# A backbone layer on eight cores: projection begun with the scale alone, the shift's constants added afterwards

## The chip, the cores and the metric

The kernel runs on 8 NeuronCores of one Trainium2 chip, two dies of four cores. Every core works on its own tokens (one sample of 1024 tokens and two prompts of 256) with the same weights; the cores exchange nothing. The metric is the device time of the slowest core in microseconds. A core has five engines with instruction streams of their own: PE (TensorE, the matmuls), DVE (VectorE), ACT (ScalarE), POOL (GpSimd) and SP, which here only issues DMAs. Streams run in program order and wait for each other through semaphores.

## The reference

One layer. For each group of tokens x and its conditioning vector c:

```python
shift1, scale1, gate1, shift2, scale2, gate2 = split(silu(c) @ w_ada + b_ada, 6)
h = rmsnorm(x, n1) * (1 + scale1) + shift1
xf, q, k, v = split(h @ w_in, [256, 768, 768, 768])
q, k = rmsnorm(q, qg), rmsnorm(k, kg)        # per head half of 64
q, k = rope(q), rope(k)                      # sample tokens only
o = diff_attention(q, k_all, v_all)          # 6 heads
x = x + gate1 * (concat(fft2(xf).real, o) @ w_out)
h2 = rmsnorm(x, n2) * (1 + scale2) + shift2
x = x + gate2 * conv_glu(h2)
```

New keys and values of the prompts are outputs too. The model width is 1024. As h is linear in the shift, h @ w_in is (rmsnorm(x) * (1 + scale1)) @ w_in plus a constant shift1 @ w_in for each output column.

## The kernel before

All activations are held transposed: features on the 128 partitions, tokens along a row. The 1536 tokens of a core are three blocks of 512: blocks 0 and 1 are the sample, block 2 ("the third block") the prompts. The code sets the order of the first norm by `n1_blocks = (2, 0, 1)`: the third block of x, then the first, then the second.

*Start.* SP issues the third block of x in four chunks on its queue; POOL issues, on one queue and in this order, the first block of x, four chunks of w_ada for the scale (L1386), four for the shift (L1388), a half slice of w_in (L1389), the RoPE table, another half slice, the second block of x (L1393) and two half slices more. The weights are cast to bfloat16 by the DMA. Three slices of w_in (L1381) go out when two blocks are normalised, since they land where x stood. ACT squares the chunks of x (L880), PE sums them over the partitions (L477), ACT makes the reciprocal root by Ln and Exp (L884, L886), DVE multiplies x by it (L1114). PE multiplies w_ada with the conditioning (L469), DVE adds the bias (L1100). With scale and shift there, DVE (L1124) and ACT (L897) write h in bfloat16, eight tiles of 128 features a block.

*Projection.* A unit (m, b) is output chunk m of 128 columns for block b: eight matmuls of 512 columns (L510) into one of four PSUM banks. m = 0 and 1 are the Fourier heads, 2 to 7 queries, 8 to 13 keys. A query or key unit goes down a chain: ACT squares it (L925), PE takes the mean over each half (L519), ACT does Ln and Exp (L932, L934), DVE scales it (L1160) which frees the bank; for the sample, POOL casts it (L1412) and multiplies it by the cosine (L1417), PE rotates it (L526, in bank 5), DVE multiplies by the sine (L1171) and adds (L1174). All four streams follow one list of 42 units, `order`. At step t, PE does unit t, the mean of unit t - 1 and the rotation of unit t - 3; the other engines follow suit. Twelve value groups (8 matmuls of 256 columns, L610, and 8 of 512, L612, for 128 tokens each; evicted by ACT, L940 or L945, and DVE) hang at the end of the steps in `T_V`, and the Fourier work at fixed steps. The norm of the second block is spread over steps 5 to 11.

*Behind it* come the attention (its first matmul is L707), the output projection and the feed-forward part. The names in the rows: `arena` is the one SBUF tensor in which nearly all tiles lie, `ps_all` is PSUM.

## Time and profile before

| what | us |
|---|---|
| median of 3 runs (764.45 to 766.28) | 765.88 |
| span of the profiled execution, slowest of 8 cores | 765.2 |
| spans of the 8 cores | 760.0 to 765.2 |
| PE busy in the span | 691.3 |
| DVE, ACT, POOL busy | 382.6, 357.0, 128.5 |

The profile is one execution; its page names the span, from the first to the last instruction, and no other time for it. "Busy" leaves out waiting and, for POOL, the issuing of DMAs. PE's times are those of pipelined matmuls, with modelled ends. "PEclk" is the granted clock as a share of 2.4 GHz; it is either 1.2 or 2.4 at any moment, so that a number between tells the shares. A DMA share of about 1 means that the 16 DMA engines are full. An instruction's "idle before" is followed by what released it.

### The profile page before, as it was taken

The numbers are of one execution on the slowest core, as the hardware profiler recorded it, in microseconds if no ns is written. First come the engines' busy times: TensorE is split into PE (matmuls) and PEld (weight loads), VectorE is DVE, ScalarE is ACT, GpSimd is POOL, SyncE is SP. The second block draws the span as 40 slices with busy tenths as digits, with TensorE's granted clock in tenths as the row PEclk, the third lists the DMA queues.
The fourth block names the chain that finished last, engine by engine and source line by source line (L and its number), as shares of the span: only waits on it lengthen the run. The fifth ranks groups of instructions, "written<-read, shape, count | busy, mean of one in ns | idle before, by whom it ended". The sixth has DMA issues, their size and how long they took to land.

```text
span 765.2 us, 13221 instructions; the slowest of 8 cores (760.0 to 765.2 us)
## 1 busy us (share of the span) xinstructions
PE 691.3 (90%) x4522; PEld 343.6 (45%) x4522; DVE 382.6 (50%) x682; ACT 357.0 (47%) x466; POOL 128.5 (17%) x178
## 2 busy tenths in 40 slices
PE   1339799999798998999799999999999999999998
PEld 0124354454465665555444444444444444444443
DVE  0342836566357767444676755555555555211111
ACT  2327546556888899888825533333233333000000
POOL 6001225356222213010013001110011000000000
PEclk9859999999989999999999999999999999999999
DMA  8999813812595619600009903322333122311111
GB/s 236 158 203 211 171 44 60 202 48 92 88 157 93 111 27 177 128 3 1 1 2 159 158 1 55 51 38 52 55 56 56 34 43 39 82 66 55 53 59 55
DMA packets 29600, 64.64 MB, mean 84 GB/s; under 512 B 5344, under 2 KB 12896, under 8 KB 28384
## 3 DMA queue, kind: packets, MB, share of 16 engines
q0 software_dynamic: 20640, 50.34, 37.2%
q1 hardware_dynamic: 8896, 13.46, 5.2%
q8 instruction: 39, 0.64, 0.4%
q14 instruction: 25, 0.20, 0.1%
HBM read 93.15 MB, written 9.44 MB: 134 GB/s over the span
## 4 chain that ended last, share of the span: by engine, by line
PE 75%; DVE 9%; DMA 5%; issue 5%; ACT 4%; POOL 1%; DVEq 0%; another core or an unknown queue 0%; ACTq 0%; POOLq 0%
PE ps_all L864 15%; PE ps_all L815 14%; PE ps_all L826 14%; PE ps_all L510 8%; PE ps_all L728 7%; DMA arena<-w_ada 5%; PE ps_all L707 4%; PE ps_all L612 3%; ACT arena L1018 2%; PE ps_all L775 2%; PE ps_all L668 2%; DVE arena L1290 2%; PE ps_all L610 1%; DVE arena L1238 1%; PE ps_all L519 1%
## 5 line engine op out<-in xcount | busy, mean ns | idle before, releaser
L1018 ACT ACTIVATE arena<-ps_all 128x1024 bf16<-128x1024 f32 x156 | 151.2, 1026 | 20.1 <-PE ps_all L708 19.5
L864 PE MATMUL ps_all<-arena 128*128 128x512 bf16 x528 | 114.1, 379 | 0.0
L826 PE MATMUL ps_all<-arena 128*128 128x512 bf16 x504 | 112.4, 379 | 0.8 <-DVE arena L1361 0.8
L815 PE MATMUL ps_all<-arena 128*128 128x512 bf16 x504 | 112.4, 379 | 0.7 <-DVE arena L1303 0.7
L728 PE MATMUL ps_all<-arena 128*128 128x129 bf16 x1248 | 97.3, 223 | 2.7 <-issue 1.4
L728 PEld LDWEIGHTS ps_all<-arena 128*128 128x128 bf16 x1248 | 72.2, 98 | 35.3 <-issue 34.5
L510 PE MATMUL ps_all<-arena 128*128 128x512 bf16 x336 | 82.6, 391 | 5.1 <-DVE arena L1124 3.8
L864 PEld LDWEIGHTS ps_all<-arena 128*128 128x128 bf16 x528 | 51.6, 98 | 62.4 <-issue 0.3
L826 PEld LDWEIGHTS ps_all<-arena 128*128 128x128 bf16 x504 | 49.3, 98 | 60.5 <-issue 1.2
L815 PEld LDWEIGHTS ps_all<-arena 128*128 128x128 bf16 x504 | 49.3, 98 | 60.4 <-issue 1.2
L1071 ACT ACTIVATE arena<-arena 128x1536 f32<-128x1536 f32 (+1 forms) x22 | 31.3, 1424 | 84.4 <-DVE arena L1364 75.6
L707 PE MATMUL ps_all<-arena 64*128 64x512 bf16 (+1 forms) x168 | 60.9, 374 | 6.8 <-ACT arena L1018 5.6
L1375 DVE SCALAR_TENSOR_TENSOR arena<-ps_all,mods,arena 128x512 f32<-128x512 f32 x24 | 18.0, 751 | 93.6 <-PE ps_all L864 93.6
L708 PE MATMUL ps_all<-arena 64*128 64x512 bf16 (+1 forms) x168 | 61.4, 377 | 0.0
L1368 DVE TENSOR_TENSOR arena<-arena,ps_all 128x512 bf16<-128x512 f32 x63 | 39.6, 683 | 37.2 <-ACT arena L1071 37.2
L1357 DVE SCALAR_TENSOR_TENSOR arena<-ps_all,vec,arena 128x1023 f32<-128x1023 f32 x22 | 28.2, 1282 | 58.6 <-ACT arena L1068 55.9
L510 PEld LDWEIGHTS ps_all<-arena 128*128 128x128 bf16 x336 | 33.2, 100 | 46.1 <-issue 11.8
L1063 ACT ACTIVATE arena<-ps_all,vec 128x1024 f32<-128x1024 f32 x22 | 26.5, 1203 | 48.5 <-PE ps_all L815 48.5
L1160 DVE SCALAR_TENSOR_TENSOR arena<-ps_all,vec,arena 128x512 f32<-128x512 f32 (+1 forms) x36 | 26.9, 748 | 29.0 <-ACT arena L934 27.5
L1481 POOL DMA_DIRECT2D arena<-w_gate x19 | 10.4, 547 | 161.8 <-PE ps_all L826 153.4
L925 ACT ACTIVATE arena<-ps_all 128x512 bf16<-128x512 f32 x36 | 21.5, 597 | 33.6 <-PE ps_all L510 33.1
L1475 POOL TENSOR_TENSOR arena<-arena 128x512 f32<-128x512 f32 x18 | 19.0, 1056 | 106.2 <-DVE arena L1238 106.2
(155 smaller groups left out, 802.0 us busy)
## 6 DMA issues: line engine op xcount, KB each, us to landing
arena<-w_ada POOLq DMA_DIRECT2D x24, 512.0 KB, 8.2
arena<-xT POOLq DMA_DIRECT2D x3, 2048.0 KB, 12.3
yT<-arena SPq DMA_DIRECT2D x24, 256.0 KB, 2.1
arena<-w_gate POOLq DMA_DIRECT2D x22, 256.0 KB, 3.9
arena<-w_up POOLq DMA_DIRECT2D x22, 256.0 KB, 4.6
arena<-w_down POOLq DMA_DIRECT2D x8, 704.0 KB, 7.9
arena<-xT POOLq DMA_DIRECT2D x8, 512.0 KB, 34.6
arena<-w_in POOLq DMA_DIRECT2D x3, 1024.0 KB, 36.9
```

Of the source, the lines that this page charges most:

```text
L510: ins = h.matmul(bank(pj_banks[u % 4]), win_slots[g][:, k, mc * 128:(mc + 1) * 128], hT[:, k, b * 512:(b + 1) * 512], start=(k == 0), stop ...
L707: h.matmul(bank(pr[0], n, c0), kt[0:64, :], q[0:64, :], start=True, stop=True)
L708: ins = h.matmul(bank(pr[1], n, c0), kt[64:128, :], q[64:128, :], start=True, stop=True)
L728: ins = h.matmul(o_region(r), E[:, r // 4, qb * 128:(qb + 1) * 128], v_tile(g, ti, qb), start=first and r % 3 == 0, stop=last, skip_group_ ...
L815: ins = h.matmul(bank(ffn_bank(f, b)), wg(f)[:, k, :], hT[:, k, b * 512:(b + 1) * 512], start=(k == 0), stop=(k == 7))
L826: ins = h.matmul(bank(ffn_bank(f, 3 + b)), wu(f)[:, k, :], hT[:, k, b * 512:(b + 1) * 512], start=(k == 0), stop=(k == 7))
L864: ins = h.matmul(bank(down_bank(j)), wd[d_][:, f, :], uT[:, f, b * 512:(b + 1) * 512], start=(f == 0), stop=(f == NFC - 1))
L1018: h.activation(out=E.rearrange("p c n -> p (c n)"), in_=ps_all[:, pr[0] * 512: pr[0] * 512 + 1024], func=AF.Exp, scale=0.125).then_inc(e_o ...
L1071: h.activation(out=t1[:, 0:cols], in_=t1[:, 0:cols], func=AF.Silu).then_inc(si_ok, 1)
L1160: h.scalar_tensor_tensor(out=dst, in0=src_, scalar=gcol, in1=ln_r[v % 2], op0=ALU.mult, op1=ALU.mult).then_inc(qn_ok, 1)
L1357: h.scalar_tensor_tensor(out=t1[:, 1:1024], in0=gs[:, 0:1023], scalar=w0, in1=t1[:, 1:1024], op0=ALU.mult, op1=ALU.add).then_inc(cv_ok, 1)
L1368: h.tensor_tensor(out=uT[:, f, b * 512:(b + 1) * 512], in0=t1[:, b * 512:(b + 1) * 512], in1=bank(ffn_bank(f, 3 + b)), op=ALU.mult).then_i ...
```

## The change

The scale alone (not the shift) is needed for a first form of h. With it, twelve units (`early`) are projected for the third and the first block; ACT copies each to SBUF in float32 (`raw`). When the shift's weights are in, PE multiplies the shift with the columns of w_in of those units (48 matmuls of two columns), and the constants are added to the raw units: POOL adds them to eight query units (`backlog`), DVE to the four Fourier units. h of both blocks is then written again with the shift, and the projection goes on with chunks 6 to 11 of the two blocks. The query units of the backlog run down their chain later, in six steps of values and two of the second block; POOL squares them.

The first block is handled otherwise: DVE multiplies x, the reciprocal root and the scale in one instruction for six tiles, and POOL normalises x itself meanwhile.

Transfers: on POOL's queue the scale's w_ada comes first, then two half slices of w_in, the first block of x, a half slice, the shift's w_ada, and the rest. The second block of x comes last but one, behind the normalisation of both others, as its place is used before; its norm stands in steps 25 to 29. The DFT tables are issued later on SP. Six of the value groups are steps of their own (24 to 29).

What stands in PE's row at the start, before (L477 sums of squares, L469 conditioning, L510 units, L519 means):

```order
L477 MATMUL ps_all<-arena,cbf 128x512 x16
L469 MATMUL ps_all<-sT,arena 128x2 x128
L510 MATMUL ps_all<-arena 128x512 x16
L519 MATMUL ps_all<-arena,cbf 128x512
L510 MATMUL ps_all<-arena 128x512 x8
L519 MATMUL ps_all<-arena,cbf 128x512
```

And after (L497 sums of squares, L489 conditioning, L526 units, L551 the constants, L560 means):

```order
L497 MATMUL ps_all<-arena,cbf 128x512 x8
L489 MATMUL ps_all<-sT,arena 128x2 x64
L526 MATMUL ps_all<-arena 128x512 x32
L497 MATMUL ps_all<-arena,cbf 128x512 x8
L526 MATMUL ps_all<-arena 128x512 x48
L489 MATMUL ps_all<-sT,arena 128x2 x16
L526 MATMUL ps_all<-arena 128x512 x8
L489 MATMUL ps_all<-sT,arena 128x2 x16
L526 MATMUL ps_all<-arena 128x512 x8
L489 MATMUL ps_all<-sT,arena 128x2 x32
L551 MATMUL ps_all<-shb,arena 128x2 x48
L526 MATMUL ps_all<-arena 128x512 x16
```

Twelve units and the sums of the first block moved between the two halves of the conditioning, and the chain's means begin after all of it.

POOL's row from the last early transfers on, before (L1412 and L1417 are the cast and the cosine):

```order
L1394 DMA arena<-w_in 128x8x256
L1395 DMA arena<-w_in 128x8x256
L1381 DMA arena<-w_in 128x4096 x3
L1412 CAST arena<-arena 128x512
L1417 TENSOR_TENSOR arena<-arena 128x512
```

And after (L1497 normalises x, L1474 and L1478 are transfers of w_in and x, L1510 adds the constants, L1529 and L1534 are the cast and the cosine):

```order
L1474 DMA arena<-w_in 128x8x256 x2
L1497 TENSOR_TENSOR arena<-arena 128x512 x8
L1474 DMA arena<-w_in 128x4096
L1474 DMA arena<-w_in 128x8x256
L1478 DMA arena<-xT 128x1024 x4
L1474 DMA arena<-w_in 128x8x256
L1510 TENSOR_SCALAR arena<-arena,bqc 128x512 x8
L1529 CAST arena<-arena 128x512
L1534 TENSOR_TENSOR arena<-arena 128x512
```

Sixteen operations and four more transfers now stand ahead of the first cast.

DVE's row where the second block is normalised, after (L1165 multiplies two tiles by the reciprocal root, L1184 writes h, L1274 evicts values, L1249 scales a unit of the backlog):

```order
L1165 TENSOR_TENSOR arena<-arena 128x1024
L1184 TENSOR_SCALAR arena<-arena,G,mods 128x512
L1165 TENSOR_TENSOR arena<-arena 128x1024
L1184 TENSOR_SCALAR arena<-arena,G,mods 128x512
L1274 COPY arena<-ps_all 128x512
L1249 SCALAR_TENSOR_TENSOR arena<-arena,vec 128x512
L1165 TENSOR_TENSOR arena<-arena 128x1024 x2
L1184 TENSOR_SCALAR arena<-arena,G,mods 128x512
```

Before, the first part of it reads:

```order
L1114 TENSOR_TENSOR arena<-arena 128x1024
L1124 TENSOR_SCALAR arena<-arena,G,mods 128x512 x2
L1160 SCALAR_TENSOR_TENSOR arena<-ps_all,vec,arena 128x512
L1114 TENSOR_TENSOR arena<-arena 128x1024
L1124 TENSOR_SCALAR arena<-arena,G,mods 128x512 x2
```

The four multiplies went from four steps into two; five of the eight products went to ACT.

The core of the diff:

```diff
+        raw = {u_: carve(R0 + o_, [128, 512]) for u_, o_ in raw_off.items()}
...
-        order = [(m, b) for m in (2, 3, 0, 1, 4, 5, 6, 7) for b in (2, 0)] + [
-            (0, 1), (1, 1), (2, 1), (3, 1), (4, 1), (8, 2), (5, 1), (6, 1), (9, 2), (7, 1), (8, 0), (8, 1), (10, 2), (9, 0), (9, 1),
...
+        early = [(2, 2), (3, 2), (0, 2), (1, 2), (2, 0), (3, 0), (0, 0), (1, 0), (4, 2), (5, 2), (4, 0), (5, 0)]
+        backlog = [(2, 2), (3, 2), (4, 2), (5, 2), (2, 0), (3, 0), (4, 0), (5, 0)]
+        NE0 = len(early)
+        steps = [(u, None) for u in early]
+        steps += [((m, b), (m, b)) for m in range(6, 12) for b in (2, 0)]
+        steps += [(None, u) for u in backlog[0:6]]
+        steps += [((0, 1), backlog[6]), ((1, 1), backlog[7])]
+        steps += [((m, 1), (m, 1)) for m in range(2, 12)]
+        steps += [(u, u) for u in ((12, 0), (12, 1), (13, 0), (13, 1), (12, 2), (13, 2))]
...
-        h_dve = [(0, 2, 3, 5, 6), (0, 2, 3, 5, 6), tuple(range(8))]
-        h_act = [(1, 4, 7), (1, 4, 7), ()]
+        h_block = (2, 0, 2, 0, 1)
+        h_dve = [(0, 2, 3, 5, 6), (0, 1, 2, 3, 4, 5), (0, 2, 4, 6), (0, 2, 4, 6), (0, 3, 6)]
+        h_act = [(1, 4, 7), (6, 7), (1, 3, 5, 7), (1, 3, 5, 7), (1, 2, 4, 5, 7)]
...
-        sq1_at = [(2, 0, 5), (2, 1, 6), (2, 2, 7), (2, 3, 7)]
-        rstd1_at = {8: 2}
-        xn1_at = {8: (2, 0, 1), 9: (2, 1, 2), 10: (2, 2, 3), 11: (2, 3, 4)}
+        sq1_at = [(2, 0, 25), (2, 1, 26), (2, 2, 27), (2, 3, 27)]
+        rstd1_at = {28: 2}
+        xn1_at = {28: (2, 0, 2), 29: (2, 2, 4)}
+        h1_at = {29: (0, 4)}
...
-        T_V = (16, 17, 18, 23, 25, 27, 30, 32, 34, 36, 39, 42)
+        T_V = (24, 25, 26, 27, 28, 29, 32, 33, 39, 41, 43, 46)
...
+            for p in range(4):
+                project(p)
+            for q in range(4):
+                sumsq1(1, q)
+            for p in range(4, NE0):
+                project(p)
+                if p == 9:
+                    ada_part(0, wa0[4], d_wa[4], 7)
+                if p == 10:
+                    ada_part(1, wa0[5], d_wa[5], 7)
+            ada_part(2, wa0[6], d_wa[6], 7)
+            ada_part(3, wa0[7], d_wa[7], 7)
+            h.wait_ge(shb_ok, 1)
+            for m in range(6):
+                for k in range(8):
+                    ins = h.matmul(bank(6, 2, 16 + 2 * m), win_slots[m // 4][:, k, (m % 4) * 128:(m % 4 + 1) * 128], shb[:, k, :],
+                                   start=(k == 0), stop=(k == 7))
+            ins.then_inc(bq_mm, 1)
...
                     h.wait_ge(v_eva, n)
-                    h.wait_ge(v_evd, n)
...
+                if n > 0:
+                    h.wait_ge(v_evd, n)
...
+            def keep_raw(p):
+                h.wait_ge(pj_mm, p + 1)
+                h.activation(out=raw[order[p]], in_=bank(pj_banks[p % 4]), func=AF.Copy).then_inc(raw_ok, 1)
+
+            for q in range(4):
+                square_x(0, q)
+            rstd_of(0)
+            h.wait_ge(s_G, 1)
+            h_on_act(0, 0, 4)
+            for p in range(4):
+                keep_raw(p)
+                square_x(1, p)
+            rstd_of(1)
+            h_on_act(1, 0, 4)
...
+            for p in range(4, NE0):
+                keep_raw(p)
+            h.wait_ge(ada_ev, 2)
+            h.wait_ge(pj_mm, pj_no[(5, 2)] + 1)
+            h_on_act(2, 0, 4)
+            h.wait_ge(pj_mm, NE0)
+            h_on_act(3, 0, 4)
...
+                        elif i == 1:
+                            h.scalar_tensor_tensor(out=hk, in0=x[b][:, k, :], scalar=G1[:, k, cnd:cnd + 1], in1=rstd1[1],
+                                                   op0=ALU.mult, op1=ALU.mult).then_inc(h_d, 1)
...
+            for m, b in ((0, 2), (1, 2), (0, 0), (1, 0)):
+                dst = xp[:, m, :] if b == 2 else xe[:, m, :]
...
+                h.tensor_scalar(out=dst, in0=raw[(m, b)], scalar1=bqc[:, m, cnd:cnd + 1], scalar2=None, op0=ALU.add).then_inc(xe_ok, 1)
...
+            h.wait_ge(rs1_ok, 2)
+            for k in (6, 7, 0, 1, 2, 3, 4, 5):
+                if k < 6:
+                    h.wait_ge(h_d, h_count(h_dve, 1, k))
+                h.tensor_tensor(out=x[0][:, k, :], in0=x[0][:, k, :], in1=rstd1[1], op=ALU.mult).then_inc(xnp_ok, 1)
+
+            h.wait_ge(h_d, h_count(h_dve, 3, 7))
+            h.wait_ge(h_a, h_count(h_act, 3, 7))
+            load_win(4, 0, 512, d_win[4])
+            load_win(3, 256, 512, d_win[3])
+            load_x(1)
+            load_win(3, 0, 256, d_win3a)
+
+            h.wait_ge(bq_ok, 1)
+            h.wait_ge(raw_ok, NE0)
+            for m, b in backlog:
+                cnd = 0 if b < 2 else 1
+                h.tensor_scalar(out=raw[(m, b)], in0=raw[(m, b)], scalar1=bqc[:, m, cnd:cnd + 1], scalar2=None, op0=ALU.add).then_inc(rawb_ok, 1)
...
+            def square_raw(c):
...
+                h.tensor_tensor(out=sq_r[v % 2], in0=raw[c], in1=raw[c], op=ALU.mult).then_inc(sqp_ok, 1)
```

## Rows read from the trace of the kernel before

**Rows 1.** Stages: start:end, length, busy us PE, PEld, DVE, ACT, POOL; PEclk, DMA, GB/s.

```profile
30.00:52.00 22.00, 3.84 (x115) 3.41 (x112) 13.13 (x22) 4.44 (x8) 0.00 (x0) 0.57 1.07 182
52.00:58.00 6.00, 5.89 (x17) 2.29 (x18) 1.56 (x6) 1.69 (x3) 1.61 (x3) 0.59 1.14 241
58.00:97.40 39.40, 33.38 (x147) 14.15 (x146) 22.02 (x31) 27.57 (x45) 10.16 (x10) 0.96 0.94 182
97.40:195.00 97.60, 94.82 (x508) 47.77 (x506) 58.50 (x87) 52.83 (x99) 46.28 (x51) 1.00 0.35 87
```

**Rows 2.** Chain that ended last, in time: start, us, what.

```profile
7.46 40.16 DMA arena<-w_ada
...
52.11 5.97 PE ps_all L510 x16
...
58.30 1.73 PE ps_all L510 x8
```

**Rows 3.** First half slice of w_in: issue (ns), start, time to landing.

```profile
L1389 POOL DMA_DIRECT2D arena<-w_in x1: 902/902/902, 8.0 to 8.0; - x1
...
DMA to landing us min/median/max: 43.8/43.8/43.8
```

**Rows 4.** Timeline, 10 to 64 us: start, us, engine, line, operation [idle before].

```profile
10.85 1.06 ACT L880 ACTIVATE arena<-arena 128x1024 bf16<-128x1024 f32 x1 [5.81 <-DMA arena<-xT]
...
21.03 1.06 ACT L880 ACTIVATE arena<-arena 128x1024 bf16<-128x1024 f32 x1 [2.91 <-DMA arena<-xT]
...
24.12 0.63 ACT L886 ACTIVATE arena<-arena 128x512 f32<-128x512 f32 x1
...
31.80 9.17 DVE L1114 TENSOR_TENSOR arena<-arena 128x1024 f32<-128x1024 f32 x8
...
34.87 0.57 PE L469 MATMUL ps_all<-sT,arena 128*128 128x2 bf16 x16 [2.43 <-DMA arena<-w_ada]
...
48.75 4.34 ACT L897 ACTIVATE arena<-arena,mods,G 128x512 bf16<-128x512 f32 x6 [17.46 <-DVE mods L1100]
...
48.78 4.65 DVE L1124 TENSOR_SCALAR arena<-arena,G,mods 128x512 bf16<-128x512 f32 x10 [0.18 <-DVE mods L1100]
...
54.05 1.61 POOL L1381 DMA_DIRECT2D arena<-w_in  x3 [39.92 <-DVE arena L1124]
...
58.18 0.60 ACT L925 ACTIVATE arena<-ps_all 128x512 bf16<-128x512 f32 x1 [1.80 <-PE ps_all L510]
...
60.19 0.75 DVE L1160 SCALAR_TENSOR_TENSOR arena<-ps_all,vec,arena 128x512 bf16<-128x512 f32 x1 [6.43 <-ACT arena L934]
...
63.06 0.61 POOL L1412 CAST arena<-arena 128x512 bf16<-128x512 f32 x1 [7.40 <-DVE arena L1160]
...
63.64 1.26 POOL L1417 TENSOR_TENSOR arena<-arena 128x512 f32<-128x512 f32 x1
```

**Rows 5.** Timeline, VectorE and POOL, 143 to 155 us.

```profile
143.91 0.81 POOL L1425 CAST arena<-arena 128x768 bf16<-128x768 f32 x1
...
152.39 1.27 POOL L1417 TENSOR_TENSOR arena<-arena 128x512 f32<-128x512 f32 x1
...
153.02 1.19 DVE L1174 TENSOR_TENSOR arena<-arena 128x512 bf16<-128x512 f32 x1
...
153.61 1.29 POOL L1425 CAST arena<-arena 128x768 bf16<-128x768 f32 x1
```

**Rows 6.** Timeline around the end of a value group, 100 us.

```profile
99.97 1.89 PE L510 MATMUL ps_all<-arena 128*128 128x512 bf16 x8
...
100.23 0.38 ACT L945 ACTIVATE arena<-ps_all 128x256 f32<-128x256 f32 x1 [1.02 <-PE ps_all L612]
```

**Rows 7.** A wait of TensorE (timeline), and the stretch behind it (stages).

```profile
91.72 0.59 PE L526 MATMUL ps_all<-arena,cbf 128*128 128x512 bf16 x1 [3.04 <-POOL arena L1412]
...
92.00:95.00 3.00, 3.00 (x9) 1.17 (x9) 2.05 (x3) 0.17 (x1) 0.87 (x2) 0.59 0.34 87
```

**Rows 8.** Timeline, first score matmul of the attention.

```profile
194.93 0.39 PE L707 MATMUL ps_all<-arena 64*128 64x512 bf16 x1
```

More of the change, by code:

```diff
@@ new lines, in build_nc @@
+        steps += [((m, b), (m, b)) for m in range(6, 12) for b in (2, 0)]
[3 more added lines that the diff above has]
+        steps += [(u, u) for u in ((12, 0), (12, 1), (13, 0), (13, 1), (12, 2), (13, 2))]
+        T_ALL = len(steps)
+        order = [u for u, c in steps if u is not None]
+        chain = [c for u, c in steps if c is not None]
+        ropes = [c for c in chain if c[1] < 2]
@@ L254, in is_rope, with chained, sq_no @@
+        NU = len(order)
+        pj_at = [sum(1 for u, c in steps[:t] if u is not None) for t in range(T_ALL)]
+        pj_no = {u: i for i, u in enumerate(order)}
+        qk_no = {c: i for i, c in enumerate(chain)}
+        rope_no = {c: i for i, c in enumerate(ropes)}
+        def chained(t):
+            return steps[t][1] if 0 <= t < T_ALL else None
         def is_rope(t):
-            return is_qk(t) and order[t][1] < 2
+            return chained(t) is not None and chained(t)[1] < 2
+        def sq_no(c):
+            return sum(1 for e in chain[:qk_no[c]] if (e in backlog) == (c in backlog))
@@ L472, in sumsq1 @@
             def sumsq1(i, q):
-                if i == 2:
-                    h.wait_ge(ada_ev, 2)
+                if i == 2 and q == 0:
+                    h.wait_ge(qn_ok, qk_no[order[pj_no[(0, 1)] - 1]] + 1)
                 h.wait_ge(sq1_ok, 4 * i + q + 1)
                 for k in (2 * q, 2 * q + 1):
-                    ins = h.matmul(bank(ss1_bank(i)), ones_bf, sq1[:, k, :], start=(k == 0), stop=(k == 7))
+                    ins = h.matmul(bank(ss1_bank(i)), ones_bf, sq1[:, k, :] if i < 2 else sq1b[:, k % 4, :], start=(k == 0), stop=(k == 7))
@@ L636, in pe_program @@
                     fourier_prompt(2 * (t - T_PR) + 1)
-                if t < NU and t in T_V:
+                if t in T_V and not v_alone(t):
                     values(T_V.index(t))
@@ L1138, in dve_program @@
-            h.wait_ge(ada_mm, 8)
-            h.memset(V_own[:, :, :, 128:129], 1.0).then_inc(s_ones, 1)
-            def normalised(u):
-                m, b = order[u]
-                v, w = qk_no[u], rope_no[u]
-                src_ = bank(pj_banks[u % 4])
+            h.tensor_copy(out=shb[:], in_=mods[:, 0, :, :]).then_inc(shb_ok, 1)
+            h.wait_ge(pj_mm, pj_no[(5, 2)] + 1)
+            for q in range(4):
+                h_on_dve(2, q)
+            h.wait_ge(xnp_ok, 8)
+            h.wait_ge(pj_mm, NE0)
@@ L1379, in pool_program, with load_win @@
         def pool_program(h):
[L1380 to L1386 removed]
+            def load_win(g, c0, c1, landed):
+                h.dma_start(out=win_slots[g][:, :, c0:c1], in_=w_in[g][:, :, c0:c1]).then_inc(landed, 16)
```

416 lines of the change are left out of this document (222 added, 194 removed).

## The prediction

> **What bounds the kernel now.** I read the stage table first [rows 1]. From 30 to 52 us TensorE is busy 3.8 of 22 us while the DMA engines are full (share 1.07): the kernel waits for weights. From 58 to 195 us TensorE is busy 33.4 + 94.8 = 128.2 us of 137, so there TensorE itself is the bound, with 6.0 us idle up to 97.4 and 2.8 us after. The chain of waits says which transfer ends the first wait [rows 2]: w_ada until 47.6 us, then the normalised activations, then the first projection at 52.1 us, whose first 16 matmuls take 5.97 us; later eight take 1.73. The first 16 run partly at the lower of the clock's two levels, 1.2 GHz (granted 0.59 over 52 to 58). The w_ada that ends that wait is the shift; the scale was complete at 34.9 us [rows 4]. So some 13 us of that wait are the shift's, and the change goes for them.
>
> **The change, in order of time.** I place the new marks in the old profile's clock.
>
> *Transfers.* One block of x costs 6.8 us of queue: six chunks of two queues land between 10.85 and 21.03 us [rows 4], 1.7 us a chunk. A half slice of w_in costs 51.8 - 47.6 = 4.2 us [rows 2, 3]. The scale no longer has the first block ahead of it: 34.9 - 6.8 = 28.1. Then half slice 32.3, half slice 36.5, first block of x 43.3, half slice 47.5, shift 47.5 + (47.6 - 34.9) = 60.2.
>
> *First four units.* The third block's 1/rms is there at 24.75 us as before [rows 4]; its four multiplies (9.17/8 = 1.15 each), the scale and the products are done by 32.3. Four units take 5.97 + 2 x 1.73 = 9.4 us, to 41.7. Nothing ends later for that: the next four wait for the first block.
>
> *First block.* Landing to 1/rms is 24.75 - 21.03 = 3.7 us [rows 4], so 47.0. Then VectorE does six products with both tensors in SBUF, while POOL multiplies the same block in eight pieces. Alone six cost 6 x 0.75 = 4.5 us (the nearest row, with one input in PSUM [rows 4]). But [rows 5] show a VectorE add of two SBUF tensors that began at 153.02 beside a POOL multiply and ended at 154.21, 0.55 us after POOL's 153.66; POOL's next cast, at 153.61, ended 0.69 us after that add, 1.29 long where one alone takes 0.81. They took turns. In turns a pair is 0.55 + (1.26 - 0.12) = 1.69, and six products take 0.75 + 5 x 1.69 = 9.2 us: 56.2. The ends are 51.5 and 56.2; I take 56.2, as its rows are the same sort of instruction pair. The Trainium skill (SBUF — State Buffer, "Who interferes with whom") speaks against the change here: a VectorE instruction with two SBUF inputs and a GpSimd instruction that reads SBUF exclude each other, and the later one blocks fully. By it the mark is 56.2; if it held only for the plain two-tensor form, 51.5; no row shows the scalar form with both inputs in SBUF.
>
> *Rest of the early units.* The fifth ends three matmuls after the last product, 3 x 0.37 = 1.1: 57.3. Seven units follow, 12.1 us, and four shift quarters of 0.57 [rows 4], 2.3. The clock will be low after the pause from 41.7. Before, such a start cost between 1.2 us (low for some 2.5 us after the restart at 91.72 [rows 7]) and 2.5 us (5.97 against 3.46 [rows 2]); I take 1.8. The early part ends at E = 73.5. The shift landed 13 us earlier: it has stopped being the bound.
>
> *Two blocks with the shift.* ScalarE does four products of 0.72 (4.34/6 [rows 4]) for each block, after 0.4 for the eviction: 6.2 us, then a square of 0.6 and its matmul. The fifteenth unit starts at E + 7.0 = 80.5. In that time TensorE does two units and the 48 tiny bias matmuls, which cost nothing beside the products (1.7 us, at 16 in 0.57).
>
> *What is then left for TensorE.* The old loop from 58 us held 128.2 us of busy time, of which 1.2 was low clock. Twelve units less: 128.2 - 1.2 - 12 x 1.73 = 106.2.
>
> *New waits after 80.5.* (a) POOL: the seven DMA issues wait for both blocks (E + 6.2 = 79.7), five of 0.54 and two of 0.90 [rows 3, 4], 84.2; then eight constant adds. No row shows that operation on POOL. The nearest are the cast, 0.61, and the two-tensor multiply, 1.26 [rows 4]; I take 0.61, being one-input: 4.9 us, 89.1, and the first cast 89.7. TensorE needs that cast for its first rotation at 80.5 + 3 x 1.73 + 3 x 0.22 = 86.4, and everything later stands behind it: 3.3 us, up to 8.5 by 1.26, none if the adds were free. Before, that same wait once cost 3.04 us [rows 7]. (b) Six value groups stand alone. Each waits for the last eviction, 0.26 + 0.38 after its end [rows 6], and covers only 0.3 of it with a mean-square matmul and half a rotation: 6 x 0.3 = 1.9. (c) The second block is normalised in steps 28 and 29, and step 30 needs all of it. From the end of the 28th step's values: ScalarE is 1.05 late by the two squares, evicts (0.38), does two pairs of Ln and Exp (four passes of 0.63 with gaps, 1.4 a pair) and hands over at 5.0, its gaps included; VectorE needs 4 x 1.15 + 3 x 0.46 (4.65/10) and an eviction and a product of 0.75, 7.5 together, to 12.5; ScalarE's last product and the last matmul end at 13.5. TensorE has work until 4.7 and 2.1 more: 6.7 idle, and 1.2 for the clock after such a pause: 7.9. Nothing is queued that it could do, as it runs in program order. (d) What idles after 97.4 now, 2.8, I keep.
>
> *Costed at nothing:* the Fourier units' constants on VectorE (four of 0.46) lie beside the loop's start, where VectorE waits for ScalarE; if they did not, 1.8. The key stores come earlier, beside TensorE. Attention starts at 195 [rows 8], and nothing from there on is changed.
>
> **Sum.** 80.5 + 106.2 + 3.3 + 1.9 + 7.9 + 2.8 = 202.6 against 195.0: +7.6 us. The page gives a span of 765.2 for the profiled execution and no other time of its own; the median of the runs, 765.88, lies 0.7 higher, which I keep: **773.5 us**.
>
> **Rivals.**
> *No turns between VectorE and POOL.* Then 51.5 stands for 56.2: 768.8. For it: no row has this instruction form. Against it: rows 5.
> *The second block's wait is covered* (the other side: not slower). Place: step 30. Price: 7.9 us. It decides if 1/rms of the block is there some 6 us sooner than I reckon, by ScalarE running ahead during the value groups: then 773.5 - 7.9 = 765.6, no change; with the first rival too, 760.9. For it: x is landed by about 100 us (80.2, three half slices of 4.2, 6.8), and step 25 comes at about 107 (89.7, seven units of 2.06 with their small matmuls, one value group of 2.9). Against: four 1.15 us multiplies follow 1/rms on one engine, and before the change they were spread over four steps with units between.
> *POOL's adds cost as much as its multiply:* 8 x (1.26 - 0.61) = 5.2 more, 778.7. For it: POOL has shown only these two durations at this size, and the instruction reads a scalar besides. Against it: it has one tensor input, as the cast.
> *The change does not do what it says:* the third block of x shares the queues with w_ada instead of x, and comes late. The first four units have 47.0 - 41.7 = 5.3 us of room before the fifth, up to which the time stays 773.5; each us more costs one.
>
> **How the numbers follow.** Forecast 0.45; no turns 0.15; second block covered 0.13; covered and no turns, 761 or less, 0.14; POOL dear 0.13. The favourable end is 773.5 - 4.7 - 7.9 = 760.9, the other 773.5 + 5.2 + 1.8 for the four constants = 780.5. Range 760.5 to 781; the forecast's own 768.5 to 780. A measurement of this kernel tells 0.3% (2.3 us) from no change. Faster takes the double case and 0.06 of the covered one: 0.2. Same takes the other 0.07 of that and half of the no-turns case: 0.14. Slower has the rest, 0.66.
>
> **What would show it.** First projection matmul at 32 to 33 us (30 to 52 wrong: the queue order). The fifth unit beginning near 48, its matmuls 1.7 us apart: turns; 0.75 apart: none. Shift landed near 60, its last matmul near 73. A wait of TensorE for POOL's cast at the first rotation, near 3 us, and one of 6 to 7 us at the first unit of the second block. First score matmul near 202.6. Wrong would be a loop that starts before 70, or no wait at the second block.

## The result: 4.5% slower, four times the forecast loss

The changed kernel took 799.62 us (median of 4 runs, 798.96 to 800.03) beside 766.08 of the kernel before (4 runs, 764.45 to 766.94). The ratio is 1.0446, 95% interval 1.0430 to 1.0462: 33.5 us slower where 7.6 was forecast. "Slower" was the likeliest side, but the time lies far outside the range of 760.5 to 781. In some executions the cores of a die show a lower granted clock and the time is longer (874 and 879 us in two of the four with the later reload); medians and ratios leave these out.

The profiled execution has a span of 797.9 us on core 2. First its stages, the answer to [rows 1] (start:end, length, busy us of PE, PEld, DVE, ACT, POOL; PEclk, DMA share, GB/s):

```profile
32.00:42.00 10.00, 4.42 (x12) 1.73 (x13) 6.72 (x11) 2.71 (x5) 0.00 (x0) 1.00 1.07 239
42.00:60.00 18.00, 9.39 (x35) 3.09 (x32) 9.44 (x6) 8.05 (x11) 9.39 (x6) 0.77 1.10 179
60.00:84.72 24.72, 23.09 (x188) 11.18 (x189) 8.48 (x21) 11.13 (x19) 3.50 (x4) 0.82 0.55 88
84.72:102.35 17.63, 6.37 (x30) 2.73 (x30) 2.25 (x3) 7.18 (x12) 17.60 (x17) 0.82 0.88 144
102.35:118.58 16.23, 16.23 (x67) 6.85 (x66) 9.33 (x14) 10.83 (x18) 8.07 (x10) 0.88 0.60 141
118.58:139.00 20.42, 19.46 (x112) 10.43 (x111) 12.33 (x18) 14.47 (x24) 10.97 (x12) 1.00 0.20 62
139.00:157.90 18.90, 9.44 (x32) 3.20 (x30) 13.96 (x14) 10.25 (x19) 11.06 (x11) 0.81 0.52 131
157.90:190.00 32.10, 29.61 (x153) 14.76 (x152) 24.77 (x32) 17.31 (x31) 18.10 (x20) 0.95 0.58 113
190.00:223.08 33.08, 31.50 (x169) 15.29 (x168) 22.53 (x34) 17.45 (x34) 13.21 (x15) 1.00 0.01 1
223.08:300.00 76.92, 66.00 (x824) 43.30 (x824) 41.22 (x125) 62.15 (x76) 17.93 (x26) 0.89 0.74 135
```

Two holes show. From 84.72 to 102.35 TensorE is busy 6.4 us of 17.6 while POOL is busy all the time (about 4 us of it issuing transfers), and from 139 to 157.9 it is busy 9.4 of 18.9. The granted clock is below 1 in seven of these ten stages, and was 0.96 and 1.00 in the same work before [rows 1]. The stages from 84.72 to 223.08 hold 6.37 + 16.23 + 19.46 + 9.44 + 29.61 + 31.50 = 112.6 us of busy time and 25.8 idle.

The first score matmul comes at 223.08, where it came at 194.93 [rows 8]: 28.2 us. The stretch from there to the end is longer too, 574.8 us after and 570.3 before (in the median of the eight cores 571.6 and 567.5). That is the whole 32.7 us between the two spans.

The start, from the timeline (start, us, engine, line, operation, idle before and what ended it), the answer to [rows 4]:

```profile
13.29 1.06 ACT L924 ACTIVATE arena<-arena 128x1024 bf16<-128x1024 f32 x1 [8.09 <-DMA arena<-xT]
...
27.94 1.06 ACT L924 ACTIVATE arena<-arena 128x1024 bf16<-128x1024 f32 x1 [3.16 <-DMA arena<-xT]
...
37.58 9.00 PE L526 MATMUL ps_all<-arena 128*128 128x512 bf16 x32 [5.73 <-DVE arena L1177]
...
46.67 0.60 ACT L950 ACTIVATE arena<-ps_all 128x512 f32<-128x512 f32 x1 [0.19 <-PE ps_all L526]
47.16 1.05 ACT L924 ACTIVATE arena<-arena 128x1024 bf16<-128x1024 f32 x1
...
49.82 0.63 ACT L930 ACTIVATE arena<-arena 128x512 f32<-128x512 f32 x1
50.56 10.21 DVE L1179 SCALAR_TENSOR_TENSOR arena<-arena,G 128x512 bf16<-128x512 f32 x6 [11.55 <-ACT arena L930]
...
76.66 0.94 PE L489 MATMUL ps_all<-sT,arena 128*128 128x2 bf16 x32
```

The third block's last square starts at 27.94 us, when its chunk lands; before it was 21.03 [rows 4]. The last square of the *first* block (L924 at 47.16) does not wait for its transfer: it stands behind the eviction of the fourth unit (L950 at 46.67) in ScalarE's order.

At the loop's first rotation, POOL and TensorE:

```profile
84.39 1.50 POOL L1474 DMA_DIRECT2D arena<-w_in  x2 [21.22 <-ACT arena L945]
...
88.92 12.35 POOL L1510 TENSOR_SCALAR arena<-arena,bqc 128x512 f32<-128x512 f32 x8
101.22 0.60 POOL L1529 CAST arena<-arena 128x512 bf16<-128x512 f32 x1
...
101.97 0.58 PE L567 MATMUL ps_all<-arena,cbf 128*128 128x512 bf16 x1 [11.26 <-POOL arena L1529]
102.35 3.62 PE L526 MATMUL ps_all<-arena 128*128 128x512 bf16 x8
```

Eight constant adds take 12.35 us, 1.54 each. TensorE waits 11.26 us for the cast behind them, and its next eight matmuls take 3.62 us where eight at the full clock take 1.89 [rows 6].

At the second block:

```profile
142.31 0.63 PE L526 MATMUL ps_all<-arena 128*128 128x512 bf16 x2 [2.85 <-DVE arena L1184]
144.35 1.01 PE L526 MATMUL ps_all<-arena 128*128 128x512 bf16 x2 [1.41 <-ACT arena L945]
147.39 2.14 PE L526 MATMUL ps_all<-arena 128*128 128x512 bf16 x4 [2.04 <-ACT arena L945]
...
157.33 0.38 PE L560 MATMUL ps_all<-arena,cbf 128*128 128x512 bf16 x1 [3.03 <-POOL arena L1520]
```

And at the hand-over to attention, first of after, then one row of before:

```profile
224.15 2.40 SPq L1636 DMA_DIRECT2D nkT<-arena  x2
224.76 0.60 POOL L1513 DMA_DIRECT2D arena<-xT  x1
236.74 2.11 POOL L1572 DMA_DIRECT2D arena<-w_ada  x4 [9.86 <-DMA nkT<-arena]
...
244.33 0.57 PE L699 MATMUL ps_all<-sT,arena 128*128 128x2 bf16 x16 [4.09 <-DMA arena<-w_ada]
```

```profile
200.04 2.19 POOL L1451 DMA_DIRECT2D arena<-w_ada  x4 [1.97 <-DMA nkT<-arena]
```

After, the reload of the third block (L1513) starts between the last key stores and the end of their transfer. POOL waits 9.86 us for the stores instead of 1.97, w_ada is issued 12.6 us after the first of them, and TensorE waits 4.09 us for it in the middle of attention.

### The profile page after: what moved, and what is told of

The parts are those of the page before. It is cut to its first block, busy times and chain, and to the rows that moved or that the text cites. A ratio compares the mean times of both kernels' runs of the same rounds, so it can differ in the third digit from the quotient of the medians.

```text
span 797.9 us, 13391 instructions; the slowest of 8 cores (788.7 to 797.9 us)
## 1 busy us (share of the span) xinstructions
PE 703.0 (88%) x4570; PEld 347.8 (44%) x4570; DVE 396.9 (50%) x688; ACT 365.7 (46%) x478; POOL 162.7 (20%) x204
## 3 DMA queue, kind: packets, MB, share of 16 engines
HBM read 93.15 MB, written 9.44 MB: 129 GB/s over the span
## 4 chain that ended last, share of the span: by engine, by line
PE 70%; DVE 11%; issue 6%; ACT 5%; DMA 5%; POOL 2%; DVEq 0%; SPq 0%; ACTq 0%; POOLq 0%
PE ps_all L905 14%; PE ps_all L856 13%; PE ps_all L867 13%; PE ps_all L526 7%; PE ps_all L769 6%; PE ps_all L748 4%; DMA arena<-xT 3%; PE ps_all L816 2%; PE ps_all L653 2%; ACT arena L1081 2%; PE ps_all L709 2%; DVE arena L1383 2%; POOL arena L1510 1%; PE ps_all L649 1%; DMA nkT<-arena 1%
## 5 line engine op out<-in xcount | busy, mean ns | idle before, releaser
L905 PE MATMUL ps_all<-arena 128*128 128x512 bf16 x528 | 114.1, 379 | 0.0
L867 PE MATMUL ps_all<-arena 128*128 128x512 bf16 x504 | 112.4, 379 | 0.8 <-DVE arena L1454 0.8
L856 PE MATMUL ps_all<-arena 128*128 128x512 bf16 x504 | 112.4, 379 | 0.7 <-DVE arena L1396 0.7
L526 PE MATMUL ps_all<-arena 128*128 128x512 bf16 x336 | 89.4, 414 | 21.2 <-DVE arena L1179 9.0
L769 PE MATMUL ps_all<-arena 128*128 128x129 bf16 x1248 | 99.2, 226 | 1.8 <-ACT arena L1081 1.7
L769 PEld LDWEIGHTS ps_all<-arena 128*128 128x128 bf16 x1248 | 74.1, 100 | 35.0 <-issue 34.6
L905 PEld LDWEIGHTS ps_all<-arena 128*128 128x128 bf16 x528 | 51.6, 98 | 62.4 <-issue 0.3
L867 PEld LDWEIGHTS ps_all<-arena 128*128 128x128 bf16 x504 | 49.2, 98 | 60.5 <-issue 1.2
L856 PEld LDWEIGHTS ps_all<-arena 128*128 128x128 bf16 x504 | 49.3, 98 | 60.4 <-issue 1.2
L748 PE MATMUL ps_all<-arena 64*128 64x512 bf16 (+1 forms) x168 | 61.9, 380 | 6.6 <-ACT arena L1081 4.5
L526 PEld LDWEIGHTS ps_all<-arena 128*128 128x128 bf16 x336 | 34.1, 104 | 68.0 <-issue 37.6
L749 PE MATMUL ps_all<-arena 64*128 64x512 bf16 (+1 forms) x168 | 62.3, 383 | 0.0
L1450 DVE SCALAR_TENSOR_TENSOR arena<-ps_all,vec,arena 128x1023 f32<-128x1023 f32 x22 | 28.2, 1282 | 58.6 <-ACT arena L1131 55.9
L497 PE MATMUL ps_all<-arena,cbf 128*128 128x512 bf16 x24 | 8.5, 455 | 27.0 <-ACT arena L924 27.0
L816 PE MATMUL ps_all<-arena 128*128 128x512 bf16 x128 | 31.6, 395 | 0.0
```

Source lines behind the costliest of these rows:

```text
L526: ins = h.matmul(bank(pj_banks[p % 4]), win_slots[g][:, k, mc * 128:(mc + 1) * 128], hT[:, k, b * 512:(b + 1) * 512], start=(k == 0), stop ...
L748: h.matmul(bank(pr[0], n, c0), kt[0:64, :], q[0:64, :], start=True, stop=True)
L749: ins = h.matmul(bank(pr[1], n, c0), kt[64:128, :], q[64:128, :], start=True, stop=True)
L769: ins = h.matmul(o_region(r), E[:, r // 4, qb * 128:(qb + 1) * 128], v_tile(g, ti, qb), start=first and r % 3 == 0, stop=last, skip_group_ ...
L816: ins = h.matmul(bank(tail_bank(i, m)), wout[:, k, m * 128:(m + 1) * 128], mixed(k, b), start=(k == 0), stop=(k == 7))
L856: ins = h.matmul(bank(ffn_bank(f, b)), wg(f)[:, k, :], hT[:, k, b * 512:(b + 1) * 512], start=(k == 0), stop=(k == 7))
```

## Experiments

All were timed with the kernel before on the same chip. The gain against the changed kernel is (1.0446 - ratio) x 765 us, uncertain by some 2 us. Lines and waits are those of the slowest core of a run, unless a core is named.

| run | median us | ratio (95%) | gain, us |
|---|---|---|---|
| adds on VectorE | 784.68 | 1.0268 (1.0252 to 1.0283) | 13.6 |
| reload later | 794.3 | 1.039 (two runs) | 4 |
| POOL behind VectorE | 792.20 | 1.0361 (1.0342 to 1.0380) | 6.5 |
| second block's norm earlier | 797.32 | 1.0435 (1.0418 to 1.0452) | 0.8 |
| third block first | 792.94 | 1.0358 (1.0327 to 1.0390) | 6.7 |
| four together | 774.73 | 1.0119 (1.0087 to 1.0152) | 25.0 |
| cover alone | 792.33 | 1.0358 (1.0342 to 1.0374) | 6.7 |
| six together | 764.49 | 0.9991 (0.9974 to 1.0007) | 34.8 |
| six, and ScalarE helps | 763.75 | 0.9987 (0.9974 to 1.0000) | 35.1 |
| adds in two-tensor form | 793.17 | 1.0379 (1.0351 to 1.0407) | 5.1 |
| adds beside the squares | 792.14 | 1.0360 (1.0336 to 1.0384) | 6.6 |
| before, with the late reload | 767.31 | 1.0027 (1.0015 to 1.0039) | - |

For the reload, 794.3 is the mean of two executions only, which is why it has no interval.

### POOL's adds: price, form and place

> Edit: the eight constant adds move from POOL to VectorE, behind its four constant adds for the Fourier units; nothing else. Theory (the price of POOL's adds, 8 x 1.55 = 12.4 us, is the 11.3 us wait at the first rotation): VectorE does them in 8 x 0.46 = 3.7 us at a time when it is idle, the wait falls to 0 to 1 us, and the first unit behind it, which took 3.6 us at the low clock, takes 1.9. That is 10.3 to 11.3 + 1.7: 799.6 - 12 to 13 = 787 to 788 us. Rival (the wait is POOL's place in the queue behind the transfers it issues, or comes back at the lone value groups because the last weights or the second block of x are not there yet): 795 us or more.

```diff
-            for m, b in backlog:                       # in pool_program
-                h.tensor_scalar(out=raw[(m, b)], ..., op0=ALU.add).then_inc(rawb_ok, 1)
+            for m, b in backlog:                       # in dve_program, behind the adds of xe and xp
+                h.tensor_scalar(out=raw[(m, b)], ..., op0=ALU.add).then_inc(rawb_ok, 1)
```

Measured 784.68, a gain of 13.6 us, beyond the theory's 12 to 13 by less than the uncertainty. VectorE and TensorE, timeline:

```profile
82.70 3.55 DVE L1229 TENSOR_SCALAR arena<-arena,bqc 128x512 f32<-128x512 f32 x8
...
89.57 0.38 PE L567 MATMUL ps_all<-arena,cbf 128*128 128x512 bf16 x1
```

The eight adds take 3.55 us there, and the first rotation waits for nothing. So the wait was POOL's adds and not the transfers it issues. The gain is 2.3 us more than the wait of 11.3. The slow clock behind the pause accounts for that in direction and size: on core 2 the stretch from the first rotation to the first lone value group, the same matmuls, takes 14.5 us here (granted clock 1.00) and 16.6 in the changed kernel (0.87), 2.1 us more. From there to the first score matmul the two differ by 0.9 us (103.6 and 104.5).

> Edit: POOL's eight constant adds stay where they are, but as an add of two tensors, the second being the constant repeated along the row, instead of a tensor and a scalar of each partition. Question: is 1.55 us the price of an add on POOL at this size, or of the form with the scalar? If of the form, each takes 1.26 us as POOL's multiply of two tensors did, eight end 2.3 us sooner, the wait at the first rotation is 9.0 instead of 11.3 us, and the time 797. If every in-place add with the constants costs the same: 1.55 us, no change, 799.6. If a repeated operand is dearer: more than 1.55 us each and 801 or more.

```diff
-                h.tensor_scalar(out=raw[(m, b)], in0=raw[(m, b)], scalar1=bqc[:, m, cnd:cnd + 1], ...
+                h.tensor_tensor(out=raw[(m, b)], in0=raw[(m, b)], in1=bqc[:, m, cnd:cnd + 1].to_broadcast([128, 512]), ...
```

None of the three expectations held: the adds became cheaper than the multiply.

```profile
87.30 8.01 POOL L1510 TENSOR_TENSOR arena<-arena,bqc 128x512 f32<-128x512 f32 x8
```

1.0 us each, where the scalar form took 1.54 and the multiply of two full tensors 1.26 [rows 4]. TensorE's wait fell from 11.3 to 6.9 us, and the time by 5.1. The price in the changed kernel belongs to the form of the instruction (0.5 us of 1.54) as well as to the engine (1.1 us, as VectorE does the scalar form in 0.44).

> Edit: POOL's eight adds in the form of the change, at 1.55 us each, but each stands just before the square of its unit, in the lone value groups and at the second block, instead of all eight ahead of the first cast. Question: was it the price or the place? Place: POOL is idle for 1 to 3 us before most squares there, the wait at the first rotation falls to 0 to 1 us, and the run gains as with the adds on VectorE, 786 to 788, perhaps 1 to 2 us less where the add stands before the last two squares. Price: the adds delay squares in the value groups by what they saved, 795 or more.

```diff
+                h.tensor_scalar(out=raw[c], in0=raw[c], scalar1=bqc[:, m, cnd:cnd + 1], ..., op0=ALU.add).then_inc(rawb_ok, 1)
+                h.wait_ge(rawb_ok, backlog.index(c) + 1)
                 h.tensor_tensor(out=sq_r[v % 2], in0=raw[c], in1=raw[c], op=ALU.mult)...   # square_raw
```

Between the two: a gain of 6.6, half of what VectorE gave. The wait at the first rotation is gone, but TensorE now waits 7.8 us in four pieces for POOL's squares (the longest 4.4). So the place mattered, since half came back without a change of price, and the price too: POOL had not 1.55 us to spare ahead of every square.

### The hand-over to attention

> Edit: the reload of the third block of x (2 MB) is issued behind the first four w_ada transfers of attention instead of in the last projection step; nothing else. Theory (the last two key stores share the queues with that reload and take 9.9 us, POOL waits for them before it issues w_ada, and TensorE then waits 4.1 us for w_ada in attention): the stores take 2 to 3 us, w_ada is issued 7 us earlier, the 4.1 us wait and the slow clock after it go: 799.6 - 4.1 to 6 = 793.5 to 795.5. Rival (the start of attention is slow because of the low clock after the end of the projection, 226 to 232 us, whatever the stores do): 798.5 or more.

```diff
-                if t == 47:
-                    h.wait_ge(f2_mm, 4)
-                    reload_x(2)
             for n in range(4):
                 load_wa1(n)
+            h.wait_ge(f2_mm, 4)
+            reload_x(2)
```

About 4 us, at the lower edge of what was expected. POOL's wait for the stores is again that of before, and TensorE no longer waits for w_ada.

```profile
227.63 2.20 POOL L1569 DMA_DIRECT2D arena<-w_ada  x4 [2.02 <-DMA nkT<-arena]
229.80 0.57 POOL L1513 DMA_DIRECT2D arena<-xT  x1
```

> The kernel before, with one edit: its reload of the third block of x moves from two thirds of the projection to the last projection step, as the change has it; nothing else. Theory (this one moved transfer, not anything of the projection, cost 4 to 4.5 us of the change): POOL's wait for the key stores grows from 2.0 to 8 us or more, TensorE waits for w_ada in attention: 4 us more than before, 768 to 770. Rival (it needs the change's late key stores too; before, the last stores are out before the reload can hinder them): no change, 764 to 766.

```diff
-                if t == 32:
+                if t == T_END - 2:
                     h.wait_ge(f2_mm, 4)
                     reload_x(2)
```

The kernel before lost 0.27% (0.15 to 0.39), 2.1 us, between the two expectations. Its stores were out before the reload (POOL waits 1.8 us for them), but w_ada then shares the queues with 2 MB of x, and TensorE waits 3.0 us for it.

```profile
212.27 0.54 PE L658 MATMUL ps_all<-sT,arena 128*128 128x2 bf16 x16 [3.00 <-DMA arena<-w_ada]
```

So the late reload costs some 2 us by itself. That it costs 2 more where it comes before the last stores have landed is not shown: the reload stands one step further back here (behind the 42 units) than in the change (at the last of its 48 steps), and 4 and 2.1 are both uncertain. By the median of the eight cores the stretch behind the first score matmul is 567.5 us before, 571.1 in this run, 571.6 in the changed kernel and 569.6 with the later reload.

### The start: turns, and the third block

> Edit: POOL's normalisation of the first block, after its two pieces that ScalarE needs, waits until VectorE's six products of that block are done. Theory (the six products took 10.2 us because the two engines take turns on SBUF): two turns of 1.67 and four products alone at 0.75 make 6.3 us, matmuls of the fifth unit are 0.75 apart from the third on, the early units end 3.9 us sooner: 795.7. Rival 1 (the scalar form with two SBUF inputs itself takes 1.67 us, whether POOL works or not): no change, 799.6. Rival 2 (the later end of POOL's own pieces, or the shift, holds the blocks with the shift): 798 or more, with the fifth unit earlier all the same.

```diff
                 if k < 6:
-                    h.wait_ge(h_d, h_count(h_dve, 1, k))
+                    h.wait_ge(h_d, h_count(h_dve, 1, 7))
```

VectorE's six products, the same instructions:

```profile
49.04 6.17 DVE L1179 SCALAR_TENSOR_TENSOR arena<-arena,G 128x512 bf16<-128x512 f32 x6 [10.94 <-ACT arena L930]
```

6.17 us instead of 10.21, as reckoned from two turns and four products alone; the scalar form by itself takes 0.74. Both rivals fall. The gain is 6.5, not 3.9. Counted on each core from the first of these products, the matmuls for the constants (L551) come 5.4 us sooner and the first score matmul 6.6 sooner (medians of the eight cores), so the whole gain lies ahead of the attention. The products are 4.0 of it. The granted clock is also higher behind them (1.00 from 60 to 70 us on core 2, 0.73 in the changed kernel), but on core 2 the stretch from the last product to the end of the early part is only 0.2 us shorter (16.6 against 16.8), so what the rest is made of stays open.

> Edit: the third block of x is issued by POOL ahead of the scale's w_ada, on the same queue, instead of by SyncE beside it; nothing else. Theory (the third block landed at 27.9 us because it shared the queues with w_ada; its four units then ended at 46.6, and the first block's squares, which ScalarE does between the evictions of these units, came 3.5 us later than its landing allows): the third block lands by 12 to 15 us, the first unit starts at 28 to 33, the first block's 1/rms is there near 47, all later marks 3.5 us earlier: 799.6 - 3.5 = 796. Rival (the first block itself lands late, and the first units have room before the fifth): the first unit starts earlier, but 1/rms of the first block stays at 50 or later: 799 or more.

```diff
-            for q in range(4):                              # in sp_program
-                h.dma_start(out=x[2][:, 2 * q:2 * q + 2, :], ...)
+            load_x(2)                                       # in pool_program, ahead of the scale's w_ada
```

On core 2 the last square of the third block starts at 16.27 us (27.94 without the edit) and the first block's 1/rms is done 2.0 us sooner:

```profile
16.27 1.06 ACT L924 ACTIVATE arena<-arena 128x1024 bf16<-128x1024 f32 x1 [0.19 <-DMA arena<-xT]
...
33.43 9.13 PE L526 MATMUL ps_all<-arena 128*128 128x512 bf16 x31 [4.29 <-DMA arena<-w_in]
...
47.87 0.63 ACT L930 ACTIVATE arena<-arena 128x512 f32<-128x512 f32 x1
```

The early part ends at 74.9 us instead of 77.6 on this core, and 6.2 and 7.4 sooner on cores 0 and 4. The first unit now waits for w_in, and the cores fall into two groups: on cores 0, 3, 4 and 6 it starts at 29.7 to 30.2 us, on the others at 33.1 to 33.5. The latter decide the time: the latest first score matmul of the eight cores comes 3.4 us sooner (220.82 against 224.18), as the theory has it. The time fell by 6.7. So the late third block is a real term, worth 3.4 us by the marks and up to 6.7 by the time.

> Edit: four edits together, the adds on VectorE, the reload behind w_ada, POOL behind VectorE in the first block, and the third block of x first on POOL's queue. If the causes are separate terms of one path, the gains add: 13.6 + 4.0 + 6.1 (as measured alone) + 3.5 = 27.2, so 799.6 - 27 = 772 to 773. Rival (something that was hidden comes up: the shift's landing near 61 us, or the second block of x, whose transfer waits for the blocks with the shift): 776 or more, with a transfer named as the releaser in the second block or before the blocks with the shift.

A gain of 25.0, where 27.2 was expected and the four alone add up to 30.8; 774.7 lies between the theory's 773 and the rival's 776. The two edits of the start overlap: on core 2 they bring the end of the early part from 77.6 to 70.5, where the 5.4 (to 72.2) and the 2.7 of the two alone would make 69.5, and the first rotation waits 1.0 us for POOL again. No transfer releases TensorE in the second block, so the rival's reason is not there.

### The second block

> Edit: squares of the second block of x in steps 24 and 25 (were 25 to 27), 1/rms in step 26 (was 28), its four multiplies one in each of steps 26 to 29 (were two in 28 and two in 29), ScalarE's products spread over 27 to 29. Theory (9.5 us of idle TensorE at the first unit of the second block is the norm chain standing in two steps before it, and POOL's square behind it): idle falls to 1 to 2 us, the clock gives back 1 to 2 us more: 790 to 792. Rival (the lone value groups have no spare time on ScalarE and VectorE: each grows by what is moved into it): 797 or more. A third reading (the block of x has not landed so early): the first square of step 24 waits for a transfer, about 118 us into the span.

```diff
-        sq1_at = [(2, 0, 25), (2, 1, 26), (2, 2, 27), (2, 3, 27)]
-        rstd1_at = {28: 2}
-        xn1_at = {28: (2, 0, 2), 29: (2, 2, 4)}
+        sq1_at = [(2, 0, 24), (2, 1, 24), (2, 2, 25), (2, 3, 25)]
+        rstd1_at = {26: 2}
+        xn1_at = {26: (2, 0, 1), 27: (2, 1, 2), 28: (2, 2, 3), 29: (2, 3, 4)}
```

No gain outside the uncertainty, 0.8. The edit also lets the reciprocal root wait for the first key stores, which read the place it is written to; ScalarE did not stand still for that. The block had landed in time, and the idle time in the second block's first unit fell from 6.3 to 3.5 us, but VectorE's multiply now stood ahead of a value group's eviction:

```profile
136.01 3.52 PE L653 MATMUL ps_all<-arena 128*128 128x512 bf16 x8 [2.15 <-DVE arena L1272]
...
156.69 0.59 PE L560 MATMUL ps_all<-arena,cbf 128*128 128x512 bf16 x1 [3.04 <-POOL arena L1523]
```

The rival is right: the wait moves into the value groups, and the one for POOL's square stays.

> Edit: the changed kernel with one edit, three units, (12,2), (12,0), (13,0), and the seventh and eighth value group moved from the end and the middle of the projection to between the six lone value groups and the second block, the block's four multiplies one a step; POOL's adds, the reload, the turns and the queues stay as the change has them. Theory (the second block's wait is a lack of other work in TensorE's program order: 9.5 us idle and 1 to 3 us of slow clock behind it; the earlier norm could not help because it stood on the same engines as the value groups' evictions): 799.6 - 7 to 11 = 789 to 793, idle before the second block's first unit under 3 us. Rival (VectorE and POOL are full there, by taking turns, and give back what is won as waits for evictions, squares and casts): 796 or more.

```diff
+        steps += [(u, u) for u in ((12, 2), (12, 0), (13, 0))]
         steps += [((0, 1), backlog[6]), ((1, 1), backlog[7])]
         ...
-        T_V = (24, 25, 26, 27, 28, 29, 32, 33, 39, 41, 43, 46)
+        T_V = (24, 25, 26, 27, 28, 29, 31, 32, 40, 42, 44, 47)
```

A gain of 6.7, just short of the 7 to 11 expected.

```profile
152.19 1.89 PE L654 MATMUL ps_all<-arena 128*128 128x512 bf16 x8 [2.23 <-DVE arena L1270]
...
156.13 0.59 PE L527 MATMUL ps_all<-arena 128*128 128x512 bf16 x2 [0.76 <-DVE arena L1185]
...
164.23 0.50 PE L561 MATMUL ps_all<-arena,cbf 128*128 128x512 bf16 x1 [3.21 <-POOL arena L1521]
```

TensorE waits only 0.8 us in the second block's first unit, but 2.2 us for VectorE's eviction of a value group and 3.2 for POOL's square behind it. What TensorE lacked there was other work in its row; what is left is what POOL and VectorE give back.

### All together

> Edit: the four edits, and two more. (1) Between the six lone value groups and the second block stand three units of other blocks, (12,2), (12,0), (13,0), and two value groups, 3 x 2.1 + 2 x 2.6 = 11.5 us of TensorE, while the second block is normalised one multiply a step. (2) The shift's quarters of w_ada stand behind the ninth and tenth early unit, the third block's products with the shift are made while TensorE does the last two early units, and two units of the third block come before the first of the first block. Theory (idle at the second block, 9.5 us with a cold clock behind it, and 7 us at the blocks with the shift, are waits that lack other work, not prices): 9 to 11 and 4 to 6 us go: 772.5 - 15 = 757 (755 to 760). Rival (VectorE, ScalarE and POOL have no time left there, as in the run with the earlier norm): 768 or more.

764.49, even with the kernel before, where 757 was expected. Two of the stages (columns as in the first table of the result):

```profile
66.00:82.00 16.00, 16.00 (x125) 7.92 (x122) 11.49 (x26) 14.23 (x23) 5.95 (x9) 1.00 0.66 98
...
120.00:140.00 20.00, 14.14 (x72) 6.79 (x72) 16.72 (x19) 12.31 (x22) 15.57 (x14) 1.00 0.44 132
```

At the blocks with the shift no idle time is left (PE busy 16.00 of 16.00 us), but only some 2 us were won there, not 4 to 6: from VectorE's first product of the first block to the loop's first mean it takes 27.0 us, and took 29.1 with the four edits (medians of the eight cores). The "7 us" were for the most part work: with the four edits TensorE is busy 5.95 of these 7.1 us. At the second block the wait in the first unit fell to 0.8 us, as the theory said. But from 120 to 140 TensorE is busy only 14.1 of 20 us, and around there it waits for POOL's square (3.2), VectorE's eviction (2.2) and a cast (1.2), so the rival holds for the rest.

> Edit: the six edits of the run that came out even with the kernel before, and two more: the squares of the last two kept units go from POOL to ScalarE, and the second half's eviction of the seventh and eighth value group from VectorE to ScalarE. In the run before this one TensorE still waited 3.2 us for POOL's square behind a transfer issue and a cast, 2.2 us for VectorE's eviction, and 1.2 us for a cast, while ScalarE had 5.6 of 15 us free there. Theory: these 5 to 6 us go, 764.5 - 5.5 = 759 (757 to 761), 0.7% faster than the kernel before. Rival (ScalarE's own chain of logarithm and exponential becomes late by what it takes on): 763 or more, with TensorE waiting for ScalarE near the second block.

```diff
+                    h.activation(out=sq_r[...], in_=raw[chained(t)], func=AF.Square).then_inc(sqp_ok, 1)
+                    if n in (6, 7):
+                        h.activation(out=V_own[:, i, 2:6, 0:128], in_=bank(7)..., func=AF.Copy).then_inc(v_evd, 1)
```

763.75, ratio 0.9987 (0.9974 to 1.0000): the expected 759 is missed, and with an interval that reaches 1.0000 this cannot be told from the kernel before. The rival's time came true, but not by its reason: TensorE waits only 0.3 us for ScalarE near the second block. The square's wait is gone. TensorE waits 2.0 us for VectorE's product in its place, and its idle time between first rotation and first score went only from 11.8 to 10.1 us on core 6.

## Why the prediction was wrong

The forecast's last sum set against the trace, in us. The last column adds up to the miss at the first score matmul (20.5), apart from rounding.

| step of the prediction | said | measured | miss |
|---|---|---|---|
| fifteenth unit starts | 80.5 | 84.72 | +4.2 |
| (a) wait at the first rotation | 3.3 | 11.26 | +8.0 |
| (b) six lone value groups | 1.9 | 0.96 | -0.9 |
| (c) second block, idle | 6.7 | 9.46 | +2.8 |
| (d) idle kept | 2.8 | 2.49 + 1.58 | +1.3 |
| TensorE's work with its clock | 106.2 + 1.2 | 112.6 | +5.2 |
| first score matmul | 202.6 | 223.08 | +20.5 |
| from there to the end | 570.3 | 574.8 | +4.5 |

**What held.** The turns: matmuls of the fifth unit came 1.67 us apart, 1.69 was said from [rows 5], and the run with POOL behind VectorE shows the cause. The Trainium skill's rule (SBUF — State Buffer, "Who interferes with whom") agrees, for the scalar form too. The shift's transfer no longer bound anything: its last quarter was issued at 10.1 and landed 50.8 later, at 60.9 (60.2 said):

```profile
L1487 POOL DMA_DIRECT2D arena<-w_ada x4: 547/552/563, 8.6 to 10.1; - x4
...
DMA to landing us min/median/max: 43.3/47.5/50.8
```

The stretch from the early part to the fifteenth unit was 84.72 - 77.60 = 7.1 (7.0 said). The idle time before the second block's matmuls was 2.85 + 1.41 + 2.04 = 6.3 (6.7 said).

**What failed, by size.**

- *(a) The price of POOL's adds.* I took the cast, 0.61, as nearest row and the two-tensor multiply, 1.26, as the upper bound. The add measured 1.54: the bound itself was wrong. "Nearest by the number of tensor inputs" was no measure, as the scalar form cost more than either two-tensor form. The third rival, POOL dear, came true beyond its own price; with what follows from it the term is worth 13.6 us.
- *The clock.* I gave 1.2 and 1.8 us to two pauses; the pauses were longer and there were more of them, and 5.2 us more of busy time came out. With the adds on VectorE the same stretch (core 2) holds 110.3 us of busy time instead of 112.6, so 2.3 of the 5.2 go with that one pause; the rest is not isolated.
- *"Nothing from there on is changed".* This step passed over a line of the diff: the reload of the third block moved from step 32 to 47, next to the key stores and ahead of attention's w_ada, while I had the key stores coming earlier; four of six do, the last two not. The stretch behind became 4.5 us longer, and taking that one line back returned about 4.
- *The third block's 1/rms "as before".* It came 6.9 us later, because its chunks shared the queues with w_ada instead of x. This was the fourth rival, but with 5.3 us of room that did not exist: ScalarE squares the first block between the evictions of the first units, so a late first unit delays the first block's norm at once. Its 1/rms came at 50.45 us instead of 47.0; of the 4.2 us by which the fifteenth unit is late, this makes 3.5, and the products' 10.2 us instead of 9.2 make 1.0; 0.3 were won again behind them. The Trainium skill (DMA: Bandwidth & Descriptors, "Issuing engines are not separate DMA queues") says that transfers interleave whoever starts them; by it the SyncE queue gave the third block no way of its own, and the landing at 27.94 agrees.
- *Behind (c),* 3.0 us for POOL's square of a kept unit, which stands behind a cast, a transfer issue and a multiply: the prediction counted POOL's eight squares nowhere.

**The rivals.** The second block's wait was not covered by ScalarE running ahead, the mechanism by which the prediction had the change come out even. Its idle time in the first unit was right to 0.4 us. The run with other units in front shows that work in TensorE's own row covers it (0.8 us left), where the earlier norm did not.

**What stays open.** Moving the third block gained some 3 us more than the marks up to the first score matmul show. The stretch behind that mark runs from 568.2 to 574.8 us among the cores of the changed kernel alone, so these 3 us may not be the edit's. Whether the change's idea can win at all is open: with every wait named here taken away or reduced, it is even with the kernel before.

## What to carry to other kernels

When work moves to an engine on which that very instruction form has no row, take as upper bound something well above the dearest row of it, and ask first whether the engine's queue feeds the engine that is the bound. Read every moved line of a diff against each queue it now stands next to, also those far from what the change is about: a moved 2 MB reload cost some 4 us here. A wait that appears in a program-ordered engine can be covered by other work ahead of it in that engine's row (6.7 us won here); moving the waited-for work earlier on engines that had no time left there only moved the wait (0.8 us).
